# A layer norm in two scans in place of three, and the last norm's vectors loaded into row buffers that come free earlier

## The chip, the core and the metric

The kernel runs on one core of one Trainium2 chip. The metric is the device time of one execution in microseconds (us). Three executions of the kernel before took 2350.18 to 2353.36 us, with a median of 2352.22 us. All rows come from one further, profiled execution.

## The reference, cut to what matters

One layer of a decoder is computed for 512 prompt tokens and 32 sample tokens of 1024 features. Each half of the layer ends with a norm of a residual sum:

```
def layer_norm(x, g, b):
    xf = x.astype(jnp.float32)
    mu = xf.mean(-1, keepdims=True)
    var = jnp.square(xf - mu).mean(-1, keepdims=True)
    return ((xf - mu) * lax.rsqrt(var + LN_EPS) * g + b).astype(x.dtype)

hp = layer_norm(ALPHA * hp + mix_p, ln1_g, ln1_b)
hp = layer_norm(ALPHA * hp + peer_ffn(hp, ...), ln2_g, ln2_b)   # peer_ffn: a lookup of experts, weighted rows added up
```

The sample tokens go through the same two norms. Their result y is the last output that is stored.

## The kernel before, in words

The 544 tokens are five tiles: four of 128 prompt tokens (0 to 3) and one of 32 sample tokens (QT = 4). The five engines have one instruction stream each, written by hand, and wait for each other by semaphores. The stages follow one another: input projection, attention, the state-space part, the output projection with the first norm (`dve_out`, line 1462), the expert queries (`pe_query`), the top-k on VectorE, the expert activations (`pe_up`), and the expert values (`sp_values`, `dve_values`, `pe_values`). `sp_final`, `pe_final`, `dve_final` and `act_final` (from line 2103) close the kernel with the second norm and the stores of y.

In the last stage SyncE (SP) loads blocks of the value table from DRAM (line 1966). ScalarE and VectorE split each number into a high and a low part, and TensorE adds products for tiles 0 to 2 in PSUM (lines 188 to 190). For tile 3 (DT) and the sample tile the experts' rows are gathered one per token: GpSimd issues an indirect DMA for each of 320 rows into a ring of 8 row buffers (`gather`, line 1739; row g goes into buffer g mod 8), and VectorE dots (`dot`, line 1905) or adds up (`weighted_row`, line 1909) each row and counts it in the semaphore `row_done`. The buffers are the list `gring` (line 1718): buffers 0 to 5 lie one behind the other from column unit 108 on, 4 units each, and buffers 6 and 7 at units 42 and 46. The last block of `dve_values` adds three rows, the first of them ahead of the last split (line 2093), the other two behind it.

`layer_norm` (line 1299) is the same code for both norms. It runs on VectorE for one tile: the residual sum (1303), two statistics (1308), their merge (1310), the addition of epsilon to the variance (1312), the reciprocal (1315) of the root that ScalarE takes in between (`act_root`, 1326), then three scans over the whole tile (1317, 1319, 1321). `step` counts each instruction in a semaphore, and `step.wait` makes VectorE wait until all counted ones are finished. `g` and `b` are the norm's two vectors, spread over 128 partitions (512 KB each).

The first norm treats the tiles in the order 0, 1, 2, sample, 3. The output projection on TensorE runs meanwhile, and only its last tile (norm number 4) has nothing behind it that TensorE could do: `turn_h` transposes its result, ScalarE and VectorE split it, ScalarE issues three DMAs (line 1499) and splits the first query weights (1527), GpSimd takes their low part (1535), and TensorE starts the queries.

The second norm treats the tiles in the order 3, sample, 0, 1, 2. SP waits until all 320 rows are added (line 2104), loads the two vectors (2105, 2106) into buffers 0 and 1 of the ring, and then stores each tile when its norm is finished (2110). VectorE waits for both vectors before the first sum (line 2121). The results stand in `yres`, two slots in turn, in buffers 4 and 5; the sums stand in `hpre2`, in buffers 2 and 3. TensorE folds the sample tile's parts after the last row (line 2117).

The few lines that set the order at the end of the kernel before:

```
sp.wait_ge(row_done, 2 * UROWS)                    # 2 * UROWS = 320
sp.dma_start(lng2, t["ln2_g"]).then_inc(ln2_in, 16)
sp.dma_start(lnb2, t["ln2_b"]).then_inc(ln2_in, 16)
...
dve.wait_ge(ln2_in, 32)
```

Of the kernel before, what the change touches and what calls it, by code (L numbers as in the profile page):

```python
# [11 lines left out]
ALU = mybir.AluOpType  # L12
# [4 lines left out]
D = 1024  # L17
# [28 lines left out]
RING = 8  # L46
# [3 lines left out]
def rows(i):  # L50

    return P if i < QT else NS
# [96 lines left out]
def layer(nc, t):  # L149

    ctx = ExitStack()
    with ctx:
        def sem(name):
            return ctx.enter_context(nc.semaphore(name))
# [16 lines left out]
        def shaped(v, dims):  # L171
            if len(dims) == 2:
                v = v.rearrange("p (a b) -> p a b", b=dims[1])
            elif len(dims) == 3:
                v = v.rearrange("p (a b c) -> p a b c", b=dims[1], c=dims[2])
            return v

        def cut(at, *dims):
            n = int(np.prod(dims))
            assert at * KW + n <= 206 * KW, (at, dims)  # L180
            return shaped(arena[:, int(at * KW):int(at * KW) + n], dims)
# [1108 lines left out]
        bst6, mv = small(784, 2, 12), small(808, 2, 2)  # L1290
# [8 lines left out]
        def layer_norm(dve, n, i, dst, work, g, b, product, loaded):  # L1299

            r, s, step = rows(i), n % 2, ln_step
            x, residual = work[0:r, s], loaded()
            step(dve.scalar_tensor_tensor(x.rearrange("p (b n) -> p b n", b=2), residual.rearrange("p (b n) -> p b n", b=2), ALPHA,
                                          product, ALU.mult, ALU.add))
            lnm["sum", n] = step.base + step.n
            step.wait(dve)
            for k in range(2):
                step(dve.bn_stats(bst6[0:r, s, 6 * k:6 * k + 6], x[:, k * 512:(k + 1) * 512]))
            step.wait(dve)
            step(dve.bn_aggr(mv[0:r, s], bst6[0:r, s]))  # L1310
            step.wait(dve)
            step(dve.tensor_scalar(mv[0:r, s, 1:2], mv[0:r, s, 1:2], EPS, None, ALU.add))
            lnm["var", n] = step.base + step.n
            dve.wait_ge(ln_root, n + 1)
            step(dve.reciprocal(mv[0:r, s, 1:2], mv[0:r, s, 1:2]))
            step.wait(dve)
            step(dve.tensor_scalar(x, x, mv[0:r, s, 0:1], mv[0:r, s, 1:2], ALU.subtract, ALU.mult))
            step.wait(dve)
            step(dve.tensor_tensor(x, x, g[0:r], ALU.mult))
            step.wait(dve)  # L1320
            step(dve.tensor_tensor(dst, x, b[0:r], ALU.add))
            lnm["out", n] = step.base + step.n

        def act_root(act, n, i):
# [137 lines left out]
        def dve_out(dve):  # L1462
            dve.wait_ge(ln_in, 32)
            act_ssd.wait(dve, QT, "last_kept")
            for s in range(2):
                dve.wait_ge(hn_stored[s], 16 * (NB // 2))

            def norm(n):
                i = ORDER[n]

                def loaded():
                    dve.wait_ge(xres_in[n % 2], 16 * (n // 2 + 1))
                    dve.wait_ge(mixed, n + 1)
                    return xres[0:rows(i), n % 2]
                b0 = 6 if i == QT else 2 * (i % 2)
                layer_norm(dve, n, i, h1[0:rows(i), i], hpre, lng, lnb, bank[0:rows(i), b0:b0 + 2, :], loaded)

            norm(0)
            norm(1)
            low_h(dve, 0)  # L1480
            low_h(dve, 1)
            norm(2)
            norm(3)
            low_h(dve, 2)
            low_h(dve, 3)
            norm(4)
            low_h(dve, 4)
# [230 lines left out]
        gring = [cut(108 + 4 * r, D) for r in range(6)] + [cut(42, D), cut(46, D)]  # L1718
# [7 lines left out]
        row_done = sem("row_done")  # L1726
        GS = SLAB // 4
        GROUPS = PK // GRP
        UROWS = SLOTS + SLOTS_S
# [367 lines left out]

        ln2_in, y_stored = sem("ln2_in"), [sem(f"y_stored{s}") for s in range(2)]
        unfolded = sem("unfolded")
        lng2, lnb2, hpre2, yres = cut(108, D), cut(112, D), cut(116, 2, D), cut(124, 2, D)  # L2100
        LAST = (DT, QT, 0, 1, 2)

        def sp_final(sp):
            sp.wait_ge(row_done, 2 * UROWS)
            sp.dma_start(lng2, t["ln2_g"]).then_inc(ln2_in, 16)
            sp.dma_start(lnb2, t["ln2_b"]).then_inc(ln2_in, 16)
            for n, i in enumerate(LAST):
                sp.wait_ge(ln_step.sem, lnm["out", TILES + n])
                s = (TILES + n) % 2
                sp.dma_start(t["o_y"][i * P:i * P + rows(i)], yres[0:rows(i), s]).then_inc(y_stored[s], 16)  # L2110
            sp.wait_ge(y_stored[1], 48)
            sp.wait_ge(y_stored[0], 32)
# [7 lines left out]
        def dve_final(dve):  # L2120
            dve.wait_ge(ln2_in, 32)
            for n, i in enumerate(LAST):
                def loaded(n=n, i=i):
                    if i == DT:
                        dve.wait_ge(row_done, 2 * UROWS)
                    elif i == QT:
                        dve.wait_ge(unfolded, 1)
                    else:
                        dve.wait_ge(vp_done, PK + 8)
                    if n >= 2:  # L2130
                        dve.wait_ge(y_stored[(TILES + n) % 2], 16 * (n // 2))
                    return h1[0:rows(i), i]
                s = (TILES + n) % 2
                if i == DT:
                    found = acc3.rearrange("p (b n) -> p b n", b=2)
                else:
                    b = 6 if i == QT else 2 * i
                    found = bank[0:rows(i), b:b + 2, :]
                layer_norm(dve, TILES + n, i, yres[0:rows(i), s], hpre2, lng2, lnb2, found, loaded)
# [51 lines left out]
        @block.sync  # L2191
        def _(sp):
            sp_project(sp)
            sp_states(sp)
            sp_attend(sp)
            sp_ssd(sp)
            sp_out(sp)
            sp_dump5(sp)
            sp_query(sp)
            sp_up(sp)  # L2200
            sp_values(sp)
            sp_final(sp)
            sp.wait_ge(stored, stores[0])
# [68 lines left out]
```

## Time and profile before

| | |
|---|---|
| median of three executions | 2352.22 us (2350.18 to 2353.36) |
| the profiled execution's own time | 2350.7 us |
| its span, from the first to the last instruction | 2348.9 us |
| mean granted TensorE clock | 0.949 |
| busy: TensorE, VectorE, GpSimd, ScalarE | 90%, 67%, 34%, 32% of the span |
| moved by DMA | 682.81 MB, mean 291 GB/s |

Times in the rows are microseconds from the start of the span. An engine is shown as PE (TensorE), DVE (VectorE), ACT (ScalarE), POOL (GpSimd) or SP (SyncE), and a q behind the name is its instruction queue, with the DMAs it issues. L1303 is line 1303 of the kernel. A row of the timeline gives the start, the duration, the engine, the line, the operation, what it writes and reads, how many instructions were merged, and in brackets the idle time before it and what ended that time. Most buffers are cut from one tensor called arena, so that a row can carry a neighbour's name: the loads of the second norm's vectors are shown as ln_g and ln_b.

### The profile page before, as it was taken

The numbers are of one execution on the slowest core, as the hardware profiler recorded it, in microseconds if no ns is written. First come the engines' busy times: TensorE is split into PE (matmuls) and PEld (weight loads), VectorE is DVE, ScalarE is ACT, GpSimd is POOL, SyncE is SP. The second block draws the span as 40 slices with busy tenths as digits, with TensorE's granted clock in tenths as the row PEclk, the third lists the DMA queues.
The fourth block names the chain that finished last, engine by engine and source line by source line (L and its number), as shares of the span: only waits on it lengthen the run. The fifth ranks groups of instructions, "written<-read, shape, count | busy, mean of one in ns | idle before, by whom it ended". The sixth has DMA issues, their size and how long they took to land.

```text
span 2348.9 us, 34463 instructions
## 1 busy us (share of the span) xinstructions
PE 2118.7 (90%) x12253; PEld 1755.1 (75%) x12253; DVE 1571.0 (67%) x3260; ACT 745.1 (32%) x1110; POOL 807.2 (34%) x498
## 2 busy tenths in 40 slices
PE   7988999998889989999999989999788888898983
PEld 7988995555542338999999989999676666676762
DVE  1156215554662440189888789997889889898988
ACT  2122113443440002134444446653322332232321
POOL 2323320000200004356666521114544445565550
PEclk9999998999978999999999999999899999999996
DMA  9999987884967683235555578779999999999991
GB/s 354 354 358 347 357 330 281 317 333 174 339 230 289 231 296 97 63 123 172 173 170 169 171 271 288 281 275 402 386 394 394 392 394 394 392 389 395 394 389 72
DMA packets 200412, 682.81 MB, mean 291 GB/s; under 512 B 18432, under 2 KB 84352, under 8 KB 194304
## 3 DMA queue, kind: packets, MB, share of 16 engines
q1 hardware_dynamic: 151696, 508.36, 60.5%
q0 software_dynamic: 46080, 167.79, 18.7%
q10 hardware_dynamic: 2544, 5.48, 0.6%
q8 instruction: 51, 0.84, 0.1%
q14 instruction: 41, 0.34, 0.0%
HBM read 618.78 MB, written 196.32 MB: 347 GB/s over the span
## 4 chain that ended last, share of the span: by engine, by line
PE 34%; DMA 24%; issue 22%; DVE 13%; POOL 3%; ACT 3%; SPq 0%; ACTq 0%; DVEq 0%; POOLq 0%
DMA overlay<-peer_v 17%; PE bank L188 8%; PE bank L189 8%; PE bank L190 8%; DMA overlay<-peer_u 4%; DVE arena L1912 3%; DVE overlay L2089 3%; DVE arena L1907 2%; POOL overlay L340 2%; PE bank L585 2%; PE bank L601 2%; POOL overlay L1535 2%; DMA overlay<-w_in 2%; PE bank L1899 2%; PE bank L624 1%
## 5 line engine op out<-in xcount | busy, mean ns | idle before, releaser
L188 PE MATMUL bank<-overlay 128*128 128x384 f32 (+4 forms) x2856 | 988.0, 346 | 133.2 <-DVE overlay L2093 83.8
L189 PE MATMUL bank<-overlay 128*128 128x384 f32 (+4 forms) x2856 | 968.2, 339 | 0.0
L190 PE MATMUL bank<-overlay 128*128 128x384 f32 (+4 forms) x2856 | 967.4, 339 | 0.0
L188 PEld LDWEIGHTS bank<-overlay 128*128 128x128 f32 x2856 | 557.1, 195 | 194.2 <-issue 111.7
L190 PEld LDWEIGHTS bank<-overlay 128*128 128x128 f32 x2856 | 555.2, 194 | 33.5
L189 PEld LDWEIGHTS bank<-overlay 128*128 128x128 f32 x2856 | 557.4, 195 | 30.5
L1535 POOL TENSOR_TENSOR overlay<-overlay 128x1024 fp32r<-128x1024 f32 x98 | 262.7, 2683 | 208.1 <-ACT overlay L1527 208.0
L1744 POOL DMA_INDIRECT arena<-peer_rows,arena x160 | 184.1, 1150 | 364.5 <-DVE arena L1907 338.2
L1744 POOL DMA_INDIRECT arena<-peer_v,arena x160 | 229.1, 1432 | 171.7 <-DVE arena L1912 157.4
L1912 DVE SCALAR_TENSOR_TENSOR arena<-arena 128x1024 f32<-128x1024 f32 x160 | 204.2, 1276 | 0.4
L1907 DVE SCALAR_TENSOR_TENSOR arena<-arena 128x1024 f32<-128x1024 f32 x160 | 193.1, 1214 | 6.0 <-DMA arena<-peer_rows,arena 6.0
L2007 ACT CAST overlay<-overlay 128x1024 fp32r<-128x1024 f32 x128 | 134.1, 1048 | 173.8 <-DMA overlay<-peer_v 167.5
L2089 DVE TENSOR_TENSOR overlay<-overlay 128x1024 fp32r<-128x1024 f32 x128 | 155.6, 1216 | 45.3 <-ACT overlay L2007 45.1
L1527 ACT CAST overlay<-overlay 128x1024 fp32r<-128x1024 f32 x144 | 150.8, 1049 | 110.2 <-DMA overlay<-peer_u 106.6
L340 POOL TENSOR_TENSOR overlay<-overlay 128x1024 fp32r<-128x1024 f32 x44 | 104.7, 2391 | 226.9 <-ACT overlay L314 226.8
L2009 ACT CAST overlay<-overlay 128x384 fp32r<-128x384 f32 x128 | 65.7, 513 | 281.0 <-DVE overlay L2085 281.0
L1811 ACT ACTIVATE arena<-bank 128x384 f32<-128x384 f32 x128 | 63.6, 497 | 202.2 <-PE bank L190 197.6
L1384 PE MATMUL bank<-arena 128*128 128x512 f32 x256 | 120.1, 621 | 0.0
L1899 PE MATMUL bank<-arena 128*128 128x128 f32 x768 | 100.5, 277 | 12.2 <-ACT arena L1847 6.5
L1847 ACT COPY arena<-bank 128x512 f32<-128x512 f32 x96 | 98.6, 1130 | 30.1 <-PE bank L1899 30.1
L1899 PEld LDWEIGHTS bank<-arena 128*128 128x128 f32 x768 | 97.3, 193 | 13.9 <-issue 7.8
L1933 DVE TENSOR_SCALAR arena<-arena 128x128 f32<-128x128 f32 x384 | 106.6, 348 | 0.0
(221 smaller groups left out, 2033.9 us busy)
## 6 DMA issues: line engine op xcount, KB each, us to landing
overlay<-peer_u SPq DMA_DIRECT2D x128, 512.0 KB, 3.7
overlay<-peer_v SPq DMA_DIRECT2D x128, 512.0 KB, 13.0
o_ks<-cache_k SPq DMA_DIRECT2D x16, 4088.0 KB, 26.5
o_vsall<-cache_vall SPq DMA_DIRECT2D x16, 4088.0 KB, 35.6
arena<-cache_kT SPq DMA_DIRECT2D x32, 896.0 KB, 11.5
arena<-cache_v SPq DMA_DIRECT2D x56, 512.0 KB, 6.6
arena<-w_out SPq DMA_DIRECT2D x48, 512.0 KB, 5.6
act<-arena SPq DMA_DIRECT2D x128, 192.0 KB, 1.9
```

What stands on the lines that cost most here:

```text
L188: pe.matmul(out, lhs[0], rhs[0], start=start, stop=False)
L189: pe.matmul(out, lhs[0], rhs[1], start=False, stop=False)
L190: return pe.matmul(out, lhs[1], rhs[0], start=False, stop=stop)
L340: pool.tensor_tensor(ws[1][:, s], wraw[:, s], ws[0][:, s].bitcast(F32), ALU.subtract).then_inc(w_lo, 1)
L1527: act.copy(us[0][:, s], uraw[s]).then_inc(u_hi, 1)
L1535: pool.tensor_tensor(us[1][:, s], uraw[s], us[0][:, s].bitcast(F32), ALU.subtract).then_inc(u_lo, 1)
L1744: pool.indirect_dma_start(gring[g % RING], None, table, bass.IndirectOffsetOnAxis(ap=at, axis=0)).then_inc(row_in[g % RING], 16)
L1899: mm = pe.matmul(bank[:, 4 + w % 4, j * P:(j + 1) * P], hot_b[:, w % 2, j], hot_a[:, w % 2, j], start=True, stop=True)
L1907: dve.scalar_tensor_tensor(gring[r], gring[r], 1.0, h, ALU.mult, ALU.mult, accum_out=w[:, bass.ds(j, 1)]).then_inc(row_done, 1)
L1912: dve.scalar_tensor_tensor(acc, gring[r], w[:, bass.ds(j, 1)], acc, ALU.mult, ALU.add).then_inc(row_done, 1)
L2007: act.copy(vs[0][:, j], vraw[:, k]).then_inc(v_hi, 1)
L2089: dve.tensor_tensor(vs[1][:, j], vraw[:, k], vs[0][:, j].bitcast(F32), ALU.subtract).then_inc(v_lo, 1)
```

## The change

The norm's first scan now subtracts the mean and multiplies with g, and stands ahead of the wait for ScalarE's root. The second scan multiplies with the reciprocal root and adds b. The second norm's vectors go into row buffers 4 and 5, and SP waits for the last rows in these two buffers. The results move to the place of buffers 0 and 1.

```diff
             step(dve.tensor_scalar(mv[0:r, s, 1:2], mv[0:r, s, 1:2], EPS, None, ALU.add))
             lnm["var", n] = step.base + step.n
+            step(dve.scalar_tensor_tensor(x, x, mv[0:r, s, 0:1], g[0:r], ALU.subtract, ALU.mult))
             dve.wait_ge(ln_root, n + 1)
             step(dve.reciprocal(mv[0:r, s, 1:2], mv[0:r, s, 1:2]))
             step.wait(dve)
-            step(dve.tensor_scalar(x, x, mv[0:r, s, 0:1], mv[0:r, s, 1:2], ALU.subtract, ALU.mult))
-            step.wait(dve)
-            step(dve.tensor_tensor(x, x, g[0:r], ALU.mult))
-            step.wait(dve)
-            step(dve.tensor_tensor(dst, x, b[0:r], ALU.add))
+            step(dve.scalar_tensor_tensor(dst, x, mv[0:r, s, 1:2], b[0:r], ALU.mult, ALU.add))
             lnm["out", n] = step.base + step.n
...
-        lng2, lnb2, hpre2, yres = cut(108, D), cut(112, D), cut(116, 2, D), cut(124, 2, D)
+        lng2, lnb2, hpre2, yres = gring[4], gring[5], cut(116, 2, D), cut(108, 2, D)
         LAST = (DT, QT, 0, 1, 2)
 
+        def last_row(slot):
+
+            return max(g for g in range(2 * UROWS) if g % RING == slot) + 1
+
         def sp_final(sp):
-            sp.wait_ge(row_done, 2 * UROWS)
+            sp.wait_ge(row_done, max(last_row(4), last_row(5)))
             sp.dma_start(lng2, t["ln2_g"]).then_inc(ln2_in, 16)
             sp.dma_start(lnb2, t["ln2_b"]).then_inc(ln2_in, 16)
```

## Rows read from the trace of the kernel before

**Rows 1.** The page's slices: GB/s moved by DMA in 40 equal slices.
```profile
GB/s 354 354 358 347 357 330 281 317 333 174 339 230 289 231 296 97 63 123 172 173 170 169 171 271 288 281 275 402 386 394 394 392 394 394 392 389 395 394 389 72
```

**Rows 2.** Windows: stretch, its length, busy us (instructions) PE PEld DVE ACT POOL, PEclk, DMA, GB/s.
```profile
1600.00:2285.00 685.00, 603.20 (x2544) 486.23 (x2543) 599.11 (x792) 205.42 (x277) 362.05 (x276) 0.94 1.04 393
2297.00:2304.80 7.80, 7.80 (x36) 6.45 (x35) 7.80 (x10) 3.27 (x4) 0.00 (x0) 1.00 0.00 1
...
2291.90:2294.60 2.70, 2.69 (x6) 2.16 (x7) 2.70 (x4) 1.05 (x2) 0.76 (x1) 0.50 0.40 108
...
886.10:891.80 5.70, 5.70 (x25) 5.70 (x26) 0.00 (x0) 0.28 (x1) 5.70 (x3) 0.50 0.62 189
...
895.00:1300.00 405.00, 403.51 (x2538) 398.27 (x2537) 278.46 (x1050) 144.21 (x184) 223.09 (x84) 1.00 0.44 138
```

**Rows 3.** Chain that ended last, 2200 to 2349 us: start, duration, what.
```profile
2307.86 0.02 SPq L2104
...
2308.30 4.12 DMA arena<-ln_b
...
2312.43 1.24 DVE arena L1303
```

**Rows 4.** Timeline of DVE, 2285 to 2349 us.
```profile
2303.50 1.28 DVE L1912 SCALAR_TENSOR_TENSOR arena<-arena 128x1024 f32<-128x1024 f32 x1
...
2305.17 2.66 DVE L1912 SCALAR_TENSOR_TENSOR arena<-arena 128x1024 f32<-128x1024 f32 x2
2312.43 1.23 DVE L1303 SCALAR_TENSOR_TENSOR arena<-arena 128x1024 f32<-128x1024 f32 x1 [4.61 <-DMA arena<-ln_b]
...
2315.26 0.15 DVE L1312 TENSOR_SCALAR arena<-arena 128x1 f32<-128x1 f32 x1
2315.68 0.16 DVE L1315 RECIPROCAL arena<-arena 128x1 f32<-128x1 f32 x1 [0.27 <-ACT arena L1326]
2315.88 0.81 DVE L1317 TENSOR_SCALAR arena<-arena 128x1024 f32<-128x1024 f32 x1
2316.72 1.23 DVE L1319 TENSOR_TENSOR arena<-arena 128x1024 f32<-128x1024 f32 x1
2317.99 1.22 DVE L1321 TENSOR_TENSOR arena<-arena 128x1024 f32<-128x1024 f32 x1
2319.13 1.20 DVE L1303 SCALAR_TENSOR_TENSOR arena<-arena,bank 32x1024 f32<-32x1024 f32 x1
...
2341.89 0.15 DVE L1312 TENSOR_SCALAR arena<-arena 128x1 f32<-128x1 f32 x1
...
2344.62 1.22 DVE L1321 TENSOR_TENSOR arena<-arena 128x1024 f32<-128x1024 f32 x1
```

**Rows 5.** Timelines of DVE, PE and ACT around the end of the first norm.
```profile
876.33 1.22 DVE L1321 TENSOR_TENSOR arena<-arena 128x1024 f32<-128x1024 f32 x1
...
877.61 1.97 PE L1447 MATMUL bank<-arena 128*128 128x128 f32 x8 [6.93 <-DVE arena L1321]
886.02 0.59 PE L188 MATMUL bank<-overlay 128*128 128x272 f32 x1 [6.44 <-POOL overlay L1535]
...
882.49 3.89 ACT L1527 CAST overlay<-overlay 128x1024 fp32r<-128x1024 f32 x4 [2.29 <-issue]
```

**Rows 6.** Waits of SP's queue, 2250 to 2349 us: total, times, longest.
```profile
SPq L2104 <- DVE arena L1912: 26.1, 1, 26.1
```

**Rows 7.** Timeline of PE at the end, and of SP's stores.
```profile
2309.90 1.90 PE L2117 MATMUL bank<-arena 128*32 128x512 f32 x4
...
2319.24 26.96 SPq L2110 DMA_DIRECT2D o_y<-arena  x5
```

**Rows 8.** Groups of DVE instructions by shape, whole span: busy us, mean ns, idle before.
```profile
L1912 DVE SCALAR_TENSOR_TENSOR arena<-arena 128x1024 f32<-128x1024 f32 x160 | 204.2, 1276 | 0.4
L1907 DVE SCALAR_TENSOR_TENSOR arena<-arena 128x1024 f32<-128x1024 f32 x160 | 193.1, 1214 | 6.0 <-DMA arena<-peer_rows,arena 6.0
...
L1224 DVE SCALAR_TENSOR_TENSOR arena<-arena 128x512 f32<-128x512 f32 x8 | 5.7, 749 | 0.1
```

**Rows 9.** DMA issues of the page: engine, count, KB each, median us to landing.
```profile
overlay<-peer_v SPq DMA_DIRECT2D x128, 512.0 KB, 13.0
```

## Prediction

> **What bounds the kernel now.** I read the page first, for where the DMA works and where it stops. From slice 28 on it moves 386 to 402 GB/s, and in the last slice only 72 [rows 1]; the window from 1600 to 2285 us has a DMA share of 1.04 at 393 GB/s [rows 2]. That stretch ends with its bytes, and VectorE has idle time in it (599 of 685 us busy). Then I followed the chain of waits backwards from the end. After the last row VectorE stands still: SP is released at 2307.86 us, the second vector's transfer runs 4.12 us, and the first sum starts at 2312.43 [rows 3]. From there the timeline of VectorE shows five norms one behind the other, with no other engine's work between them but the root: the first takes 6.70 us from its sum to the next sum, and the last scan of the last norm ends at 2345.84 [rows 4]. The store and the close take 3.06 us more, to 2348.9. So 38 us at the end are serial, and the change works on these. The third view is the end of the first norm: TensorE waits 6.93 us for norm 4's last scan, transposes, and starts the queries at 886.02 [rows 5]. From 895 to 1300 us it is busy 403.5 of 405 us [rows 2], so whatever starts it earlier is carried on.
>
> **The early load.** The last rows in buffers 4 and 5 are 316 and 317 (mod 8), so SP waits for a count of 318 in place of 320. The timeline has one row instruction ahead of the last split, which is row 317, ending at 2304.78, and two behind it, ending at 2307.83 [rows 4]. SP has then stood in this wait for 26.1 us [rows 6], so nothing of its own holds it, and no work of another engine is queued behind it. It is released 2307.84 - 2304.78 = 3.06 us earlier. The DMA engines are as empty as at the old place: 1 GB/s from 2297 to 2304.8 [rows 2], with all value blocks and rows landed. From SP's release to the first sum took 2312.43 - 2307.86 = 4.57 us; the same again puts it at 2309.37. VectorE is free at 2307.83, so 1.5 us of its wait remain, and the load is still what is late. Term: **-3.06 us**. Bounds: nothing gained if the load lands no sooner, and 4.6 us if it were quick enough for VectorE to be late instead; I take 3.06 as the same two transfers in an equally empty DMA. The two moves of memory cost nothing: buffers 0 and 1 hold rows 312 and 313 last, finished long before the first result. The next waits have room: TensorE's folding ends at 2311.80 [rows 7] and is wanted at about 2314.9; a result slot is reused two norms later, 11 us, against a store of at most 3.06 us.
>
> **Two scans for three.** Before, from the start of line 1312 to the next norm's sum: 2319.13 - 2315.26 = 3.87 us. It holds the wait for ScalarE's root (0.42 to the reciprocal's start), the reciprocal (0.20 to the next start) and three scans of 0.81, 1.23 and 1.22 [rows 4]. After: the first new scan waits for nothing behind line 1312. VectorE starts an instruction without a wait some 0.08 before the record of the one ahead ends (2319.13 against 2317.99 + 1.22), hence 0.07 after line 1312's start. Its form, one scalar per partition and a second tensor, in place, with two operations, is that of line 1912: 1.276 us, 160 times [rows 8]. The same instruction with a constant took 1.214 (line 1907), and two half-width ones of line 1224 would be 1.50 [rows 8]; the fastest scan of this tile is 0.81 (line 1317, one tensor) [rows 4]. No row shows a subtraction in it, so for the first scan the ends are 0.81 and 1.50, and I take 1.276 for both as the nearest row in shape and operands. The reciprocal now comes 1.20 after the first scan's start; the root needed 0.42 and is hidden under that scan (0.42 per norm if it weren't). Then 0.20 to the second scan and 1.20 to the next sum: 0.07 + 1.20 + 0.20 + 1.20 = 2.67. Gain 1.20 a norm. For the last norm, to the end of its scan: 2345.84 - 2341.89 = 3.95 before, 0.07 + 1.20 + 0.20 + 1.28 = 2.75 after, again 1.20. Five norms at the end: **-6.00 us**.
>
> The rows thus make a fused scan hardly dearer than a plain one. The Trainium skill (VectorE: DVE Perf Modes, Rules for kernel authors) advises against fusing chained operations for speed, since a flush follows each anyway, and to cut their count instead. By its first half nothing would be gained here, by its second one scan of three is; line 1912 speaks for the second.
>
> **The first norm.** The same code runs there five times, but TensorE is busy with the output projection until norm 4. Norm 4's result comes 1.19 us earlier, and with it the transposes, ScalarE's split, its DMA issues, its first weight split (882.49) and the queries (886.02) [rows 5]; none of these waits for anything else there. Term: **-1.19 us**, if it is carried to the end. What can change it is TensorE's clock: after this pause it ran at 0.50, which is 1.2 GHz, from 886.1 to 891.8, while after the pause at 2291.9 it had that for 2.7 us only [rows 2]. The difference, 3.0 us at half the speed, is 1.5 us either way; I take none. The Trainium skill (TensorE: Matmul & The Clock Gate, Part 1) says that the gate's clockwork runs free of the kernel, so that the moment of the rise depends on where the first products fall; the two rows agree in that they differ.
>
> **Sum.** 3.06 + 6.00 + 1.19 = 10.25 us. The profiled execution's 2350.7 us (span 2348.9 and 1.8 around it) would become 2340.45. It lies 1.5 below the median, so the median becomes 2352.22 - 10.25 = 2342.0 us.
>
> **Rivals.**
>
> *The first norm's gain is lost on the way.* For it: the long stretch up to 2285 us is bound by bytes [rows 2]. Against: its loads are released by buffers, whose users follow the queries. 2352.2 - 9.06 = 2343.2 us, chance 0.10.
>
> *The load lands no sooner, or SP is not released sooner.* For it: a value block of the same 512 KB took 13.0 us to land while the DMA was full [rows 9]. Against: the empty window. 2352.2 - 7.19 = 2345.0 us, chance 0.05.
>
> *Each fused scan costs its two parts.* 0.81 + 1.23 = 2.04 and 0.81 + 1.22 = 2.03, less 0.08 each where overlapped: 0.07 + 1.96 + 0.20 + 1.95 = 4.18 against 3.87, 0.31 lost on six norms, 1.9 in all, against 3.06: 2351.0 us, no change. Against it stands line 1912. Chance 0.04. The skill's advice above would point here.
>
> *Fused scans at line 1317's rate.* 0.07 + 0.73 + 0.20 + 0.73 = 1.73, a gain of 2.14 on six norms and 3.06: 2336.3 us. No row of two tensors is that fast. Chance 0.03.
>
> *The full stretch falls into a worse rhythm, and the kernel is slower.* Everything from 886 us on is shifted, and between 1600 and 2285 us the gathers and the value loads share the DMA at 393 GB/s. Below 393 x 685 / 695.25 = 387 GB/s over all of it the gain is gone, below 385 the kernel is over 0.2% slower. At the lowest full slice, 386 [rows 1], the stretch takes 12.4 us more: 2354.4 us. For it: slices do differ. Against: only one of twelve is that low. Chance 0.04.
>
> **How the numbers follow.** The forecast has the remaining 0.74. Its own spread is the clock's 1.5, the first scan's upper end of 1.50 (0.22 on six norms, 1.3 us), the load's 1.5 downwards, and the runs' own spread of 1.6: about 2338.5 to 2346. This holds the first two rivals too, and leaves out the others and the tails, under 2 in 10. A measurement of this kernel can tell about 0.2%, 4.7 us, from no change. The forecast, the first two rivals and the double-rate one are all faster by more: 0.92, less 0.01 for a bad sample. The costly scans, most of the worse rhythm and that sample are within 0.2%: 0.07. A rhythm below 385 GB/s: 0.02.
>
> **What would show it.** Right: SP's loads issued some 3 us before the last row ends, VectorE's wait before the first sum at 1.5 us in place of 4.61, two scans of about 1.28 a norm, sums 5.5 us apart, no wait at the reciprocal, and queries 1.2 us earlier. Wrong: scans of over 1.5 us, a load that lands after 2311 on the old scale, a wait of the sample tile's sum for the folding, or a start of the last stage that hasn't moved.

## The result, and the profile after

Eight executions of the changed kernel took 2329.16 to 2341.17 us with a median of 2336.51; eight of the kernel before, five of them new beside the three shown above, took 2336.51 to 2353.36 with a median of 2350.63. The ratio is 0.9948, with a 95% interval from 0.9925 to 0.9971: 12.2 us less, anywhere from 7 to 18 (the two medians by themselves differ by 14.1). The forecast of 10.25 us lies inside, but the median lies 2.0 us below the stated range. The profiled execution after is the quickest of its eight: own time 2329.16 us, span 2327.4, which is 21.5 us less than the span of before. The page says so at once, and does not say where:

```profile
span 2327.4 us, 34453 instructions
```

The timeline of VectorE at the end, after (columns as in [rows 4]):

```profile
2290.66 1.27 DVE L1909 SCALAR_TENSOR_TENSOR arena<-arena 128x1024 f32<-128x1024 f32 x1
...
2292.32 2.66 DVE L1909 SCALAR_TENSOR_TENSOR arena<-arena 128x1024 f32<-128x1024 f32 x2
2296.92 1.23 DVE L1303 SCALAR_TENSOR_TENSOR arena<-arena 128x1024 f32<-128x1024 f32 x1 [1.94 <-DMA arena<-ln_b]
...
2299.75 0.15 DVE L1312 TENSOR_SCALAR arena<-arena 128x1 f32<-128x1 f32 x1
2299.82 1.28 DVE L1314 SCALAR_TENSOR_TENSOR arena<-arena 128x1024 f32<-128x1024 f32 x1
2301.01 0.16 DVE L1316 RECIPROCAL arena<-arena 128x1 f32<-128x1 f32 x1
2301.20 1.28 DVE L1318 SCALAR_TENSOR_TENSOR arena<-arena 128x1024 f32<-128x1024 f32 x1
2302.41 1.20 DVE L1303 SCALAR_TENSOR_TENSOR arena<-arena,bank 32x1024 f32<-32x1024 f32 x1
...
2323.02 1.28 DVE L1318 SCALAR_TENSOR_TENSOR arena<-arena 128x1024 f32<-128x1024 f32 x1
```

Line numbers are three lower than before behind the norm; 1909 is the adding of a row. The last row ends at 2292.32 + 2.66 = 2294.98, VectorE then waits 1.94 us for the vectors in place of 4.61, and each norm takes 5.42 to 5.49 us from sum to sum where it took 6.60 to 6.70. The chain of waits shows the load still in it, but started ahead of the last row's end:

```profile
2292.01 0.34 SPq L2106
2292.34 0.05 issue
2292.39 4.50 DMA arena<-ln_b
2296.90 0.02 issue
2296.92 1.24 DVE arena L1303
```

From the last row's end to the end of the span, which I call the tail, it is 2327.4 - 2294.98 = 32.42 us, against 2348.9 - 2307.83 = 41.07 before. So the tail gives 8.65 of the 21.5 us. For the rest I set marks that all profiles have: the first sum of the first norm (norm 0), norm 4's sum, the first query product, the end of the last row. The same timelines after, around the first norm's end:

```profile
792.26 1.22 DVE L1303 SCALAR_TENSOR_TENSOR arena<-arena,bank 128x1024 f32<-128x1024 f32 x1 [11.74 <-PE bank L1381]
...
862.55 1.22 DVE L1303 SCALAR_TENSOR_TENSOR arena<-arena,bank 128x1024 f32<-128x1024 f32 x1 [3.12 <-PE bank L1381]
...
866.83 1.28 DVE L1318 SCALAR_TENSOR_TENSOR arena<-arena 128x1024 f32<-128x1024 f32 x1
...
868.17 1.97 PE L1444 MATMUL bank<-arena 128*128 128x128 f32 x8 [5.73 <-DVE arena L1318]
877.04 0.59 PE L188 MATMUL bank<-overlay 128*128 128x272 f32 x1 [6.91 <-POOL overlay L1532]
...
870.18 3.15 ACTq L1496 DMA_DIRECT2D arena<-arena  x3
873.51 3.89 ACT L1524 CAST overlay<-overlay 128x1024 fp32r<-128x1024 f32 x4 [2.76 <-issue]
```

Norm 0 starts 8.2 us earlier than the 800.50 of before, although nothing ahead of it was changed. And while TensorE's wait for norm 4 fell from 6.93 us [rows 5] to 5.73, the first query product comes 877.04 - 862.55 = 14.49 us behind norm 4's sum, against 886.02 - 870.79 = 15.23: less than the 1.19 us that the norm gave.

### The profile page after: what moved, and what is told of

The parts are those of the page before. It is cut to its first block, busy times and chain, and to the rows that moved or that the text cites. A ratio compares the mean times of both kernels' runs of the same rounds, so it can differ in the third digit from the quotient of the medians.

```text
span 2327.4 us, 34453 instructions
## 1 busy us (share of the span) xinstructions
PE 2111.1 (91%) x12253; PEld 1756.1 (75%) x12253; DVE 1561.8 (67%) x3250; ACT 743.8 (32%) x1110; POOL 807.5 (35%) x498
## 4 chain that ended last, share of the span: by engine, by line
PE 36%; issue 22%; DMA 22%; DVE 13%; POOL 4%; ACT 3%; SPq 0%; ACTq 0%; DVEq 0%; POOLq 0%
DMA overlay<-peer_v 16%; PE bank L188 8%; PE bank L189 8%; PE bank L190 8%; DVE arena L1909 3%; DMA overlay<-peer_u 3%; DVE overlay L2086 3%; PE bank L1896 2%; DVE arena L1904 2%; POOL overlay L340 2%; POOL overlay L1532 2%; PE bank L601 2%; PE bank L585 2%; PE bank L651 1%; DMA overlay<-w_in 1%
## 5 line engine op out<-in xcount | busy, mean ns | idle before, releaser
L1896 PE MATMUL bank<-arena 128*128 128x128 f32 x768 | 100.8, 278 | 10.4 <-ACT arena L1844 6.0
```

Of the source, the lines that this page charges most:

```text
L1896: mm = pe.matmul(bank[:, 4 + w % 4, j * P:(j + 1) * P], hot_b[:, w % 2, j], hot_a[:, w % 2, j], start=True, stop=True)
```

## The experiments

Ten profiles, with the marks in us (the first two rows are the executions above; "load" and "scans" say which half of the change is in):

| kernel | scans | norm 0 | norm 4 to queries | queries to last row | tail |
|---|---|---|---|---|---|
| before | 3 | 800.50 | 15.23 | 1421.8 | 41.07 |
| after | 2 | 792.26 | 14.49 | 1417.9 | 32.42 |
| before again | 3 | 807.84 | 14.54 | 1419.0 | 41.06 |
| load alone | 3 | 803.38 | 15.13 | 1419.1 | 38.05 |
| scans alone | 2 | 799.75 | 14.58 | 1423.9 | 35.03 |
| earlier load | 2 | 801.44 | 14.87 | 1422.5 | 30.60 |
| after again | 2 | 802.12 | 14.91 | 1422.4 | 31.92 |
| after, less one copy | 2 | 802.33 | 13.23 | 1420.1 | 31.91 |
| before, issues later | 3 | 799.47 | 12.86 | 1420.6 | 41.10 |
| earlier load, issues later | 2 | 794.67 | 11.63 | 1419.7 | 30.53 |

**The kernel before once more.** No edit.

> The kernel before, unchanged, profiled once more. Marks of the profiled execution before: norm 0's sum starts at 800.50 us, from norm 4's sum to the end of the last row 1437.0 us, from there to the end of the span 41.07 us; after: 792.26, 1432.4 and 32.42. Theory (spread): only the tail of 41.07 and the 1.2 us of norm 4 belong to the change, and the other 11 us between the two profiled executions are a spread that the kernel before shows by itself: norm 0's sum anywhere from 791 to 802 us, the tail again 41.1 within 0.3. Rival (program): the changed program is faster ahead of the first norm too, so the kernel before repeats 800.5 within 2 us.

Ten executions: 2339.75 to 2357.06 us, median 2350.66, beside 29 of the same program in the same series with a median of 2353.86 and a span from 2343 to 2361. Norm 0 started at 807.84, even 7 us later than in the first profile, and the tail was 41.06. The start is also outside the 791 to 802 that the theory named, on the other side of 800.5 than the changed kernel: the rival, a start within 2 us of 800.5, is out. Over all profiles here norm 0 starts between 799.5 and 807.8 with three scans and between 792.3 and 808.4 with two, so the stretch ahead of it spreads by itself, while the tail of the kernel before repeats to hundredths.

**The two halves alone.** For the scans alone, the norm of the change and `sp_final` of before; for the load alone, the reverse. Of the first edit only the two new scans are shown; the three old ones go, as in the change:

```diff
+            step(dve.scalar_tensor_tensor(x, x, mv[0:r, s, 0:1], g[0:r], ALU.subtract, ALU.mult))
             dve.wait_ge(ln_root, n + 1)
             ...
+            step(dve.scalar_tensor_tensor(dst, x, mv[0:r, s, 1:2], b[0:r], ALU.mult, ALU.add))
```

> Two scans for three in both norms; the load of the second norm's vectors as before. Theory (serial tail): from the last row's end to the end 41.07 - 6.0 = 35.1 us, with the 4.6 us wait for the vectors unchanged, and norm 4's last scan 1.2 us sooner behind its sum (5.6 us in place of 6.76). Rival (fused scans only pay together with the early load): over 36 us. Rival (carry): the segment from norm 4's sum to the last row is shorter by some 4.6 us as in the changed kernel, about 1432; by the theory it is 1435.9 with whatever spread that stretch has. Whole: 7.2 us under the kernel before, 2343 to 2345 us on the median, inside the spread of the runs.

```diff
-        lng2, lnb2, hpre2, yres = cut(108, D), cut(112, D), cut(116, 2, D), cut(124, 2, D)
+        lng2, lnb2, hpre2, yres = gring[4], gring[5], cut(116, 2, D), cut(108, 2, D)
...
-            sp.wait_ge(row_done, 2 * UROWS)
+            sp.wait_ge(row_done, max(last_row(4), last_row(5)))
```

> Three scans as before; the vectors go into row buffers 4 and 5 as in the change. Theory (serial tail): from the last row's end to the end 41.07 - 2.7 to 3.1 = 38.0 to 38.4 us, with a wait for the vectors of 1.5 to 2.0 us; the segment from norm 4's sum to the last row not changed by it, 1437 with that stretch's spread. Rival (the load moves something in the full stretch ahead of it): that segment falls to about 1433 here too. Whole: 3 us under the kernel before, which the spread hides.

VectorE's timeline with the scans alone, then with the load alone:

```profile
2305.80 2.67 DVE L1909 SCALAR_TENSOR_TENSOR arena<-arena 128x1024 f32<-128x1024 f32 x2
2313.12 1.23 DVE L1303 SCALAR_TENSOR_TENSOR arena<-arena 128x1024 f32<-128x1024 f32 x1 [4.65 <-DMA arena<-ln_b]
```

```profile
2305.18 2.67 DVE L1912 SCALAR_TENSOR_TENSOR arena<-arena 128x1024 f32<-128x1024 f32 x2
2309.40 1.23 DVE L1303 SCALAR_TENSOR_TENSOR arena<-arena 128x1024 f32<-128x1024 f32 x1 [1.56 <-DMA arena<-ln_b]
```

The scans take 41.07 - 35.03 = 6.04 us from the tail and leave the wait at 4.65; the load takes 3.02 and leaves a wait of 1.56. They add up: 9.06. The whole times are as one would expect within their width: 2345.07 us and a ratio of 0.9970 (0.9954 to 0.9987) for the scans, 2348.92 us and 0.9985 (0.9969 to 1.0001) for the load; that interval reaches 1, so the load's gain is shown by its marks alone. From norm 4's sum to the last row the scans alone took 1438.4 us, against their rival's 1432, and the load alone 1434.2, near its rival's 1433. But the kernel before, with nothing of the change in it, took 1437.0 and then 1433.5. That stretch spreads by itself, from the queries to the last row over 6 us, and nothing of the change is read from it.

**The changed kernel once more.** No edit.

> The changed kernel, unchanged, profiled and timed once more. Theory (serial tail, norm 4's gain lost in ScalarE's queue, the rest spread): tail from the last row's end 32.4 us within 0.4, norm 4's sum to the first query product 14.4 to 15.0 us, norm 0's sum anywhere from 791 to 808; against the kernel before on the same chip 9 to 10 us less, a ratio of 0.9957 to 0.9962. Rival (something else in the change saves 2 to 4 us more, as the first comparison's 0.9948 and a profiled 2329.2 suggest): the ratio repeats 0.9948 or lower and norm 0's sum lies at 792 again.

Twelve executions: median 2343.18 us, ratio 0.9969 (0.9949 to 0.9988); tail 31.92, norm 0 at 802.12. The tail is 0.1 us under what was expected, since the wait for the vectors was 1.52 us in place of 1.94. The ratio lies above the expected 0.9957 to 0.9962, as the first one lay below it; both intervals hold it, and their mean is 0.9959, or 9.7 us. The 792.26 of the first profile was not repeated. Nothing speaks for a further saving.

**Norm 4 and the queue of ScalarE.** In the rows above ScalarE's three issues behind norm 4 took 3.15 us and were its last work before the query weights. The same queue in the kernel before:

```profile
879.62 2.69 ACTq L1499 DMA_DIRECT2D arena<-arena  x3
```

Measured from norm 4's sum they begin 1.20 us earlier after the change, and end only 0.74 us earlier in this pair. In the DMA issues of that stretch stands what ends then, the 4 MB piece of the value cache's copy that SP issued at 860.36 before and at 852.08 after. SP's row of the issue, and the copy in the DMA issues, where the last column is its time to landing, first before, then after:

```profile
860.36 0.58 SPq L275 DMA_DIRECT2D o_vsall<-cache_vall  x1
...
o_vsall<-cache_vall SPq DMA_DIRECT2D x1, 4088.0 KB, 21.5
```

```profile
852.08 0.58 SPq L275 DMA_DIRECT2D o_vsall<-cache_vall  x1
...
o_vsall<-cache_vall SPq DMA_DIRECT2D x1, 4088.0 KB, 20.8
```

So it landed at 881.86, and the issues were through at 882.31; after, at 872.88 and 873.33. In all profiles with this order the third issue ends 0.40 to 0.49 us behind the landing. To test it, the one piece of the copy was left out of the changed kernel, so that this output is not complete:

```diff
-            copy_cache(sp, 1, 4)
...
-            sp.wait_ge(copied, 16 * 32)
+            sp.wait_ge(copied, 16 * 31)
```

> The changed kernel without the one 4 MB piece of the value cache's copy that SP issues behind the query weights (o_vsall is not complete; the wait at the end counts 31 pieces). Theory: ScalarE's three DMA issues behind norm 4 (2.0 to 2.7 us with three scans, 3.15 to 3.5 with two) are held until this copy has landed, 0.4 us ahead of their end in all six profiles; without it they take 1.8 to 1.9 us, and the first query product comes 13.0 to 13.3 us behind norm 4's sum in place of 14.5 to 14.9. Rival (the issues are slow for another reason, such as the waiting ScalarE itself): still 3 us or more, and 14.5.

ScalarE's timeline without it:

```profile
880.25 1.89 ACTq L1496 DMA_DIRECT2D arena<-arena  x3
882.32 3.88 ACT L1523 CAST overlay<-overlay 128x1024 fp32r<-128x1024 f32 x4 [1.49 <-issue]
```

Three issues of 0.60 to 0.61 us each, and the queries 13.23 us behind norm 4's sum. The theory holds: it is this copy that holds the issues. By what means it does so, no run here shows. The other way round, the copy stays and the issues move behind the first four splits:

```diff
-            for g in range(1, FOLD):
-                act.dma_start(h1[g * NS:(g + 1) * NS, QT], h1[0:NS, QT]).then_inc(h_folded, 16)
...
             for s in range(4):
                 hi_of(act, s, 0)
+            for g in range(1, FOLD):
+                act.dma_start(h1[g * NS:(g + 1) * NS, QT], h1[0:NS, QT]).then_inc(h_folded, 16)
```

> The kernel before, with ScalarE's three DMA issues for the sample tile's copies moved behind its first four splits of query weights. Theory: the first split starts right behind norm 4's last split, and the first query product comes 12.8 to 13.0 us behind norm 4's sum in place of 14.5 to 15.2; the tail stays 41.07. Rival (the query weights or GpSimd are late then): 14 us or more. Whole: 2 us less than the kernel before at most, inside the spread.

The queries came 12.86 us behind norm 4's sum, the tail stayed at 41.10, and the whole time was not clear of the kernel before.

**The version with all of it.** Two scans, these issues behind the splits, and the vectors loaded behind rows 312 and 313 into the buffers they had before. The load first, alone with the scans; its only other edit against the kernel before is

```diff
-            sp.wait_ge(row_done, 2 * UROWS)
+            sp.wait_ge(row_done, max(last_row(0), last_row(1)))
```

> Two scans in both norms; the vectors stay in row buffers 0 and 1 as in the kernel before, and are loaded once the last rows of these two (312 and 313) are added, six rows ahead of the end in place of two. Theory (the load is still what is late in the changed kernel): the wait of 1.94 us before the first sum goes altogether, the tail from the last row's end becomes 32.42 - 1.9 = 30.5 us. Rival (the load then meets the last gathers and lands late): tail of 32 us or more. Whole: 1.9 us under the changed kernel, 2334 to 2336 us on the median.

```profile
2306.44 2.66 DVE L1909 SCALAR_TENSOR_TENSOR arena<-arena 128x1024 f32<-128x1024 f32 x2
2309.22 1.23 DVE L1303 SCALAR_TENSOR_TENSOR arena<-arena 128x1024 f32<-128x1024 f32 x1
```

VectorE's timeline has no wait left ahead of the first sum: 0.12 us from the end of the last row to the sum. Tail 30.60 us, median 2341.84 us, ratio 0.9955 (0.9937 to 0.9973). The tail is as expected; the median is some 6 us above the expected 2334 to 2336, which was counted from the first median of the changed kernel, 2336.51, and that one did not repeat. Then with the issues moved as well:

> Two scans in both norms, the vectors in buffers 0 and 1 loaded behind rows 312 and 313, and ScalarE's three DMA issues behind its first four splits. Theory: with the issues out of the way norm 4's 1.19 us are seen at last: the first query product 11.6 to 11.8 us behind norm 4's sum, 1.2 less than the same with three scans; tail 30.6 us. Rival (another wait holds the queries): the same 12.8 as with three scans. Whole: 10.5 us of tail and 3.3 us ahead of the queries under the kernel before, if the latter is carried through the full stretch; a ratio of 0.9942 to 0.9956.

TensorE's timeline at the first query product, first the kernel before with the issues moved, then this version:

```profile
876.58 1.97 PE L1447 MATMUL bank<-arena 128*128 128x128 f32 x8 [6.94 <-DVE arena L1321]
882.61 0.59 PE L188 MATMUL bank<-overlay 128*128 128x272 f32 x1 [4.05 <-POOL overlay L1533]
```

```profile
870.57 1.97 PE L1444 MATMUL bank<-arena 128*128 128x128 f32 x8 [5.73 <-DVE arena L1318]
876.59 0.60 PE L188 MATMUL bank<-overlay 128*128 128x272 f32 x1 [4.05 <-POOL overlay L1530]
```

The wait for GpSimd is 4.05 us in both, and from norm 4's sum to the queries it is 12.86 and 11.63 us: with the queue out of the way the third term of the forecast appears, 1.23 us. This version's median is 2334.97 us, its ratio 0.9941 (0.9920 to 0.9962), just past the expected 0.9942, against 0.9985 (0.9961 to 1.0009) for the kernel before with the issues moved. It is shown quicker than the kernel before. Against the changed kernel the two intervals overlap; the marks show 1.4 to 1.9 us of tail and some 3 us ahead of the queries, and the means of the twelve executions of each in the same series, 2343.2 and 2337.0, differ by 6.2 us with a standard error of 2.3. That all of the 3 us is carried through to the last row is not shown by the marks.

**The root.** The wait for ScalarE's root ahead of the first scan:

```diff
-            step(dve.scalar_tensor_tensor(x, x, mv[0:r, s, 0:1], g[0:r], ALU.subtract, ALU.mult))
             dve.wait_ge(ln_root, n + 1)
+            step(dve.scalar_tensor_tensor(x, x, mv[0:r, s, 0:1], g[0:r], ALU.subtract, ALU.mult))
```

> The changed kernel with the wait for ScalarE's root put ahead of the first scan in place of behind it. Theory (the root is hidden under the first scan): VectorE then waits 0.27 us per norm with nothing to do, and the first scan starts 0.42 us behind line 1312 in place of 0.07; 0.35 us for each of the five last norms, so the tail from the last row's end is 31.9 + 1.75 = 33.7 us. Rival (the order doesn't matter, the reciprocal is what the second scan waits for): tail of 32 us as in the changed kernel. Norm 4's sum to the first query product stays 14.5 to 15.0 us, since ScalarE's held issues cover 0.35 us more.

VectorE's timeline of the first of the last norms:

```profile
2311.87 1.23 DVE L1303 SCALAR_TENSOR_TENSOR arena<-arena 128x1024 f32<-128x1024 f32 x1 [2.30 <-DMA arena<-ln_b]
...
2314.70 0.15 DVE L1312 TENSOR_SCALAR arena<-arena 128x1 f32<-128x1 f32 x1
2315.12 1.28 DVE L1315 SCALAR_TENSOR_TENSOR arena<-arena 128x1024 f32<-128x1024 f32 x1 [0.27 <-ACT arena L1323]
```

The scan starts 0.42 us behind line 1312. From the first sum to the end of the span it takes 2344.1 - 2311.87 = 32.23 us, in the changed kernel 2327.4 - 2296.92 = 30.48: 1.75 us for five norms, as expected. So of the 6.04 us that the scans gave at the end 1.75 come from the place of the wait, and the other 4.3 from scanning twice in place of three times. (The tail itself, 34.53 in place of the expected 33.7, also has a load that landed later, a wait of 2.30 us.) One execution took 2345.91 us, beside 2354.84 for the kernel before. Norm 4 to the queries: 14.73 us, the queue covers the 0.35 there.

## Why the prediction was right, and where it was wrong

**The early load: right in place, and nearly in size.** Forecast 3.06 us. VectorE's wait fell from 4.61 us to 1.94 in the first profile after, to 1.52 in the second, to 1.56 with the load alone: 2.7 to 3.1. In the first one the second vector's transfer took 4.50 us in place of the 4.12 that were carried over, which is nearly all of the difference. What was said to be late next, the load itself, is late next; six rows ahead it is hidden altogether. The rival of a load that lands no sooner is out.

**Two scans: right.** Forecast 6.00 us, measured 6.04. Both scans take 1.28 us, the first with its subtraction too, so line 1912 was the right row, and neither the price of two parts nor the rate of line 1317 occurs. That the latter's price, 2336.3 us, came nearest to the measured median is chance. The unwaited start 0.07 us behind line 1312, the 1.19 us to the reciprocal and the 0.19 to the second scan are those of the sum within 0.01. The Trainium skill's advice not to fuse chained operations (VectorE: DVE Perf Modes, Rules for kernel authors) would have told against the change; its other half, fewer operations, is what these rows agree with: 2.56 us in two scans in place of 3.26 in three.

**The first norm: wrong.** The step "none of these waits for anything else there" fails. Norm 4 does end 1.2 us earlier, but ScalarE's DMA issues, which I had on the list and took as a fixed duration, end with the landing of a copy issued ten microseconds before. Norm 4 to the queries took 14.54 to 15.23 us with three scans and 14.49 to 14.91 with two; the means, 14.97 and 14.71, differ by 0.26 us in place of 1.19. In these profiles the copy was issued 10.4 to 10.6 us ahead of norm 4's sum and took 20.8 to 21.5 us to land, so it is the copy, and not the norm, that sets the start of the queries. The rival "the first norm's gain is lost on the way" came true, at another place than the full stretch that I gave it. The clock, which I had named as what could change this term, stood at 1.2 GHz (0.50 granted) when the queries began in the executions before and after alike, but not for equally long. Before, it was 0.50 from 886.1 to 891.8 us [rows 2]; here are the first microseconds of the queries after, and in the kernel before once more (columns as in [rows 2], the granted clock is the third from the end):

```profile
877.00:882.00 5.00, 4.96 (x29) 4.96 (x30) 0.00 (x0) 0.40 (x1) 5.00 (x3) 0.70 0.64 170
```

```profile
893.00:897.00 4.00, 4.00 (x24) 4.00 (x24) 0.00 (x0) 0.03 (x1) 4.00 (x2) 0.69 0.61 162
```

A mean of 0.70 over 5 us is 3 us at 0.50 and 2 at full speed. So the first profile after had some 3 us less at half speed than before, the 1.5 us that the prediction set aside; since the unchanged kernel had the short stretch too, and the scans alone the long one, this is luck and not the change. It also goes with the spread behind it: of all eleven profiles, the five with about 3 us at 0.50 took 1416.2 to 1419.7 us from the queries to the last row, the four with 5.6 to 6.1 us took 1421.8 to 1423.9, and the other two lie between. Half speed accounts for some 1.5 of these 4 us; the rest is open. The rival of a worse rhythm in the full stretch is not borne out, with 1417.9 us after and 1421.8 before.

**The range: wrong, by the spread.** The step that failed is "the runs' own spread of 1.6", taken from three executions within 3.2 us. Eight spread over 17 us, and a median of eight moved by 6.7 us when the changed kernel was timed again (2336.51, then 2343.18), while the kernel before beside it moved by 1.8 (2350.63, then 2352.45). Of the 5.5 us between the forecast median, 2342.0, and the measured one, 1.6 lie in the base: eight executions of the kernel before have a median of 2350.63 where three had 2352.22. The other 3.9 us lie in the changed kernel's own executions, and its second median is inside the range; which side of the edge the first one fell on was luck. In size: the marks give 9.15 us of tail (after again) and 0.3 ahead of the queries, about 9.4 in place of 10.25, and the two comparisons give 12.2 and 7.3.

**Where the spread is.** The larger part of it lies ahead of the norms, in stages that no kernel here edits (16 us from the earliest norm 0 to the latest, against 8 from the queries to the last row). The windows from 360 to 800 us of before, after, and before again:

```profile
360.00:800.00 440.00, 400.02 (x2492) 209.98 (x2493) 220.37 (x442) 143.75 (x348) 22.10 (x24) 0.91 0.76 283
```

```profile
360.00:800.00 440.00, 400.42 (x2510) 211.21 (x2510) 227.06 (x450) 142.86 (x348) 22.25 (x24) 0.93 0.77 285
```

```profile
360.00:800.00 440.00, 397.09 (x2473) 208.97 (x2472) 220.46 (x442) 144.10 (x347) 22.13 (x24) 0.90 0.76 279
```

The granted clock in that stretch goes with the start of norm 0: 0.93 and 792.26, 0.91 and 800.50, 0.90 and 807.84. A hundredth of granted clock over 440 us is 4.4 us of work at full speed, so in size it could be the cause. But the profile with the scan behind the root has 0.91 there and starts norm 0 at 808.39, and behind a wait the clock is low as well (0.50 behind the 6.44 us for which TensorE waited ahead of the queries before [rows 5]), so that a late start could be what lowers it. Which comes first was not tried. It stays open.

## What to carry to other kernels

Ask of every instruction that a moved step issues what else could hold it: a DMA issue has a duration in the trace, but with the 4 MB copy in flight part of that duration was a wait, and it swallowed 0.9 of the 1.2 us saved ahead of it. Look whether two operations fit one scan: two scans of 1.28 us took the place of three of 0.81, 1.23 and 1.22, and the wait for ScalarE's root, worth 0.35 us a norm, cost nothing once a scan that doesn't need it stood in front. Where executions spread by 17 us, three of them say little of the spread; marks inside the profile resolve tenths that the whole time hides, as far as the stretch between two marks does not spread itself.

## What was not expected of the hardware

ScalarE's issue of a DMA takes 0.60 to 0.61 us when the 4 MB copy is absent, and the three together up to 3.57 us while it is in flight, although the copy was issued by SP. With the issues behind the splits in ScalarE's program, its queue issued them while the splits ran: the long one, 2.44 us, then lay beside ScalarE's work and held nothing:

```profile
873.46 2.44 ACTq L1574 DMA_DIRECT2D arena<-arena  x1
874.00 2.94 ACT L1522 CAST overlay<-overlay 128x1024 fp32r<-128x1024 f32 x3
```
